# Gates of two blocks in two neighbouring PSUM banks, with one tanh for both, and four changes of order

### What is the reference?

```python
h = modulate(rms_norm(x, g_mix), shift, scale)
ux, uy, uf, ug = split_in_cols(h @ w_in)
xc = depthwise_conv(ux, conv_w, conv_b)              # context and latent
r = sigmoid(xc_head @ w_a + b_a)                     # per head and direction
i = sigmoid(xc_head @ w_x + b_x)
log_a = -8 * r * softplus(-lam)
a, b = exp(log_a), sqrt(1 - exp(2 * log_a)) * (i * xc)
y_lru = linear_scan(a, b, forward) + linear_scan(a, b, backward)
y_a = (y_lru * gelu(uy)) @ w_lru_out
y_b = fft2(uf).real @ w_f_out                        # positions x channels
x = x + gt1 * ((sigmoid(g1) * y_a + sigmoid(g2) * y_b) @ w_out)
x = x + gt2 * (relu(modulate(rms_norm(x, g_mlp)) @ w1) ** 2 @ w2)
return rms_norm(x, g_final)
```

### Which lines change?

Banks 0 to 3 become two tensors of 1024 columns (`wide`), each of two neighbouring banks. A head's gates come in three units, the context block alone and the latent blocks two by two; each unit fills both tensors, and one tanh reads each. There is one pair of them, so a unit waits for the tanh of the unit just before it. Four changes of order go with it. First, the convolution of head 0 is evicted by ScalarE instead of DVE, and all channel transforms come inside the loop at head 0. Second, the last sequence transforms and two `gate2` blocks of head 0 stand between projection blocks. Third, the modulation pieces have other places (`MODS`), and a piece goes ahead of `uy` 7 in the ring. Fourth, the second half of `gate1(3)` is put behind `lru_out(2)`.

```diff
-ZC = ((0,), (1,), (2, 3), (4, 5), (6, 7))
-ZX = ((8, 9), (10, 11), (12, 13), (14, 15), ())
-MODS = ((0, 0, 1), (1, 1, 1), (1, 1, 1), (1, 1, 1), (1, 1, 1), (1, 1, 1), (0, 0, 0), (0, 0, 0))
+ZX = ((0, 1, 2), (3, 4, 5), (6, 7, 8, 9), (10, 11, 12), (13, 14, 15))
+UNIT = ((0,), (1, 2), (3, 4))
+MODS = ((0, 0, 1), (1, 1, 1), (1, 1, 0), (1, 1, 0), (1, 1, 0), (1, 1, 0), (1, 1, 1), (1, 0, 0))
...
-    banks = [nc.alloc_psum_tensor("bank%d" % i, [128, 512], F32) for i in range(8)]
+    wide = [nc.alloc_psum_tensor("wide%d" % i, [128, 1024], F32) for i in range(2)]
+    banks = [wide[i // 2][:, 512 * (i % 2):512 * (i % 2) + 512] for i in range(4)]
+    banks += [nc.alloc_psum_tensor("bank%d" % i, [128, 512], F32) for i in range(4, 8)]
...
     # TensorE
-        def gates(h, d, b):
-            p = 10 * h + 5 * d + b
...
+        def gates(h, d, u):
+
+            p = 6 * h + 3 * d + u
             for q in range(2):
-                if p >= 2:
-                    e.wait_ge(a_g, 2 * (p - 2) + q + 1)
-                e.matmul(banks[2 * (p % 2) + q][:, 0:n], lhsT=wgt[:, 2 * q + d, :], rhs=xc[h % 2][:, XOFF[b]:XOFF[b] + n],
-                         start=True, stop=True).then_inc(pe_g, 1)
+                if p > 0:
+                    e.wait_ge(a_g, 2 * (p - 1) + q + 1)
+                for i, b in enumerate(UNIT[u]):
+                    n = BLEN[b]
...
+                    ins = e.matmul(wide[q][:, 512 * i:512 * i + n], lhsT=wgt[:, 2 * q + d, :],
+                                   rhs=xc[h % 2][:, XOFF[b]:XOFF[b] + n], start=True, stop=True)
+                ins.then_inc(pe_g, 1)
...
             conv(0, b)
-            for n in ZC[b]:
-                chan_dft(n)
+        e.wait_ge(v_fold, 16)
         for h in range(8):
-            for b in range(5):
-                gates(h, 0, b)
...
+            for u in range(3):
+                gates(h, 0, u)
+                for b in UNIT[u]:
+                    if h == 0:
+                        in_x(1, b)
+                        for n in ZX[b]:
+                            chan_dft(n)
+                    elif b < 4:
+                        in_y(h - 1, b)
...
-                    if h == 0 and b % 2 == 1:
-                        seq_dft(6 + b // 2)
+                    if h == 0 and 1 <= b < 3:
+                        seq_dft(5 + b)
+                    if h == 0 and b == 2:
+                        seq_middle()
+                        e.wait_ge(a_ny, 1)
+                        e.wait_ge(v_yf, 16)
+                        gate2(0, 0)
+                        gate2(0, 1)
...
-        gate1(3, range(8))
+        gate1(3, range(4))
         out_proj(1)
         lru_out(2)
+        gate1(3, range(4, 8))
...
     # ScalarE
-            e.activation(out=thr[d][:, do:do + n], in_=banks[2 * (p % 2)][:, 0:n], func=AF.Tanh, scale=0.5,
+            e.activation(out=thr[d][:, do:do + n], in_=wide[0][:, 0:n], func=AF.Tanh, scale=0.5,
...
     # DVE
         quad(0)
+        quad(1)
         for b in range(5):
-            conv_out(0, b)
...
+            if b == 0:
+                e.wait_ge(v_f, 10)
             x_out(1, b)
-            if b == 1:
-                quad(3)
+            if b < 2:
+                quad(2 + b)
```

More of the change, by code:

```diff
@@ L275, in build_program @@
         piece4("uy", h - 1)
+        piece_mod(h, 0)
         if h == 7:
             piece4("uy", 7)
-        piece_mod(h, 0)
         if h == 6:
@@ L483, in seq_middle @@
             ins.then_inc(pe_ny, 1)
-        def gates(h, d, b):
-            p = 10 * h + 5 * d + b
[L487 to L491, removed]
-            for q in range(2):
-                if p >= 2:
-                    e.wait_ge(a_g, 2 * (p - 2) + q + 1)
-                e.matmul(banks[2 * (p % 2) + q][:, 0:n], lhsT=wgt[:, 2 * q + d, :], rhs=xc[h % 2][:, XOFF[b]:XOFF[b] + n],
-                         start=True, stop=True).then_inc(pe_g, 1)
+        def gates(h, d, u):
+            p = 6 * h + 3 * d + u
+            for q in range(2):
+                if p > 0:
+                    e.wait_ge(a_g, 2 * (p - 1) + q + 1)
+                for i, b in enumerate(UNIT[u]):
+                    n = BLEN[b]
+                    if d == 0 and q == 0:
+                        e.wait_ge(v_f, 10 * h + 5 + b + 1)
+                        if b == 0:
+                            e.wait_ge(d_wgt, 16 * (h + 1))
+                    ins = e.matmul(wide[q][:, 512 * i:512 * i + n], lhsT=wgt[:, 2 * q + d, :],
+                                   rhs=xc[h % 2][:, XOFF[b]:XOFF[b] + n], start=True, stop=True)
+                ins.then_inc(pe_g, 1)
         def bank_for(kind, i):
@@ L552, in gate1 @@
                 elif i == 2:
-                    e.wait_ge(a_g, 160)
+                    e.wait_ge(a_g, 96)
                 elif i == 0:
@@ L696, in pe_prog @@
                     four_out(5, b)
-            for b in range(5):
-                gates(h, 1, b)
-                if b < 4:
+            for u in range(3):
+                gates(h, 1, u)
+                for b in UNIT[u]:
+                    if b == 4:
+                        continue
                     if h == 0:
@@ L715, in pe_prog @@
             if h == 0:
[L716 to L720, removed]
+                gate2(0, 2)
+                gate2(0, 3)
             if h == 7:
@@ L811, in x_out, with conv_out @@
             e.activation(out=dst, in_=banks[4 + b % 2][:, 0:CT if b == 4 else 512], func=AF.Identity).then_inc(v_f, 1)
+        def conv_out(h, b):
+            i = 10 * h + 5 + b
+            n = BLEN[b]
+            cb = vecs[:, V_CB + h:V_CB + h + 1]
+            bank = banks[4 + i % 2]
+            e.wait_ge(pe_f, i + 1)
+            ins = e.activation(out=xc[h % 2][:, XOFF[b]:XOFF[b] + n], in_=bank[:, 0:n], func=AF.Identity, bias=cb)
+            if b == 0:
+                ins = e.activation(out=xc[h % 2][:, TL:TL + n], in_=bank[:, 0:n], func=AF.Identity, bias=cb)
+            ins.then_inc(v_f, 1)
         def z_out(n):
@@ L817, in z_out, with gates @@
                          func=AF.Identity).then_inc(a_z, 1)
-        def gates(h, d, b):
+        def gates(h, d, u):
             col = d * 8 + h
-            if h > 0 and b == 0:
+            if h > 0 and u == 0:
                 e.wait_ge(v_bt, 2 * (h - 1) + d + 1)
-            n = BLEN[b]
-            do = DOFF[d][b]
-            p = 10 * h + 5 * d + b
+            do = DOFF[d][UNIT[u][0]]
+            n = CT if u == 0 else 1024
+            p = 6 * h + 3 * d + u
             e.wait_ge(pe_g, 2 * p + 1)
-            e.activation(out=thr[d][:, do:do + n], in_=banks[2 * (p % 2)][:, 0:n], func=AF.Tanh, scale=0.5,
+            e.activation(out=thr[d][:, do:do + n], in_=wide[0][:, 0:n], func=AF.Tanh, scale=0.5,
                          bias=hv[:, HBA + col:HBA + col + 1]).then_inc(a_g, 1)
             e.wait_ge(pe_g, 2 * p + 2)
-            e.activation(out=thi[d][:, do:do + n], in_=banks[2 * (p % 2) + 1][:, 0:n], func=AF.Tanh, scale=0.5,
+            e.activation(out=thi[d][:, do:do + n], in_=wide[1][:, 0:n], func=AF.Tanh, scale=0.5,
                          bias=hv[:, HBX + col:HBX + col + 1]).then_inc(a_g, 1)
@@ L836, in decay @@
                 e.wait_ge(v_h, 2 * (h - 1) + d + 1)
-            e.wait_ge(a_g, 20 * h + 10 * d + 10)
+            e.wait_ge(a_g, 12 * h + 6 * d + 6)
             e.activation(out=aa[d][:], in_=thr[d][:], func=AF.Exp, scale=hv[:, HCS + col:HCS + col + 1],
@@ L972, in act_prog @@
         x_out(4)
-        for n in range(0, 8, 2):
-            z_out(n)
+        for b in range(5):
+            conv_out(0, b)
         def p_out(n):
@@ L982, in act_prog @@
         for h in range(8):
[L983 to L988, removed]
+            for u in range(3):
+                gates(h, 0, u)
+                for b in UNIT[u]:
+                    if h > 0 and b < 4:
+                        gelu(h - 1, b)
+                    elif h == 0:
+                        for n in ZX[b]:
+                            if n % 2 == 0:
+                                z_out(n)
             if h == 0:
@@ L998, in act_prog @@
                 p_out(1)
[L999 to L1006, removed]
+            for u in range(3):
+                gates(h, 1, u)
+                for b in UNIT[u]:
+                    if b < 4 and h == 0:
+                        p_out(2 + b)
+                    elif b < 4 and h < 7:
+                        gate2(h, b)
+                    elif b < 4:
+                        gelu(7, b)
             if h == 7:
@@ L1045, in act_prog @@
             if b == 0:
-                gate1(3, range(3, 8))
+                gate1(3, (3,))
+            if b == 1:
+                gate1(3, range(4, 8))
         squares2(3)
@@ L1395, in vec_prog @@
                     x_out(h + 2, b)
-                if h == 0 and b == 3:
+                if h == 0 and b == 2:
                     y_four(7)
@@ L1465, in load_gates @@
             if h > 0:
-                e.wait_ge(pe_g, 20 * h)
+                e.wait_ge(pe_g, 12 * h)
```

(2 more changed lines are left out.)

### Where does the old version spend its time?

How to read it: one execution, slowest core, us unless ns; L and a number is a source line. 1 busy time by engine, 2 the same in 40 slices (tenths; PEclk the granted TensorE clock), 3 DMA queues, 4 the chain that set the end, 5 groups by cost and what they waited for, 6 DMA issues and landing times.

```text
span 1068.1 us, 14811 instructions; the slowest of 8 cores (1061.8 to 1068.1 us)
## 1 busy us (share of the span) xinstructions
PE 979.3 (92%) x5070; PEld 470.0 (44%) x5070; DVE 550.2 (52%) x754; ACT 496.7 (47%) x679; POOL 166.1 (16%) x166
## 2 busy tenths in 40 slices
PE   2588798999999889999997999999999999999996
PEld 0234433444444434344443444444444444444685
DVE  5588665677887787634477742124211421223224
ACT  3375464988898898713433453003310331023211
POOL 4101110533552300107314010000000000000000
PEclk9689899999999999999999999999999999999998
DMA  9973012454536323593245989902020102001202
GB/s 227 186 201 76 17 15 41 58 86 70 74 57 97 46 29 46 80 225 136 80 159 101 201 176 161 214 16 79 1 80 1 60 20 79 1 1 79 80 1 80
DMA packets 23098, 91.75 MB, mean 86 GB/s; under 512 B 2545, under 2 KB 7282, under 8 KB 15986
## 3 DMA queue, kind: packets, MB, share of 16 engines
q0 software_dynamic: 12960, 45.09, 27.4%
q1 hardware_dynamic: 10066, 45.71, 12.4%
HBM read 119.11 MB, written 16.78 MB: 127 GB/s over the span
## 4 chain that ended last, share of the span: by engine, by line
PE 77%; DVE 7%; DMA 7%; issue 5%; ACT 2%; POOL 2%; DVEq 0%; SPq 0%; ACTq 0%; POOLq 0%
PE bank L629 21%; PE bank L612 21%; PE bank L529 5%; PE bank L587 5%; PE bank L510 4%; PE bank L557 3%; PE bank L425 3%; DMA wma<-wma 3%; PE bank L495 3%; PE bank L437 2%; PE bank L406 2%; PE bank L574 2%; PE bank L518 2%; DMA xb<-x 1%; DMA wg_s<-wg 1%
## 5 line engine op out<-in xcount | busy, mean ns | idle before, releaser
L629 PE MATMUL bank<-hid,w_s 128*128 128x512 bf16 (+1 forms) x1280 | 222.5, 336 | 0.0
L612 PE MATMUL bank<-hT,w_s 128*128 128x512 bf16 x1024 | 222.3, 379 | 0.0
L629 PEld LDWEIGHTS bank<-hid,w_s 128*128 128x128 bf16 x1280 | 125.2, 98 | 96.7
L612 PEld LDWEIGHTS bank<-hT,w_s 128*128 128x128 bf16 x1024 | 100.2, 98 | 122.2 <-issue 2.3
L910 ACT ACTIVATE hid<-bank 128x512 bf16<-128x512 f32 x128 | 76.4, 597 | 133.3 <-PE bank L612 133.2
L1271 DVE TENSOR_TENSOR hid<-hid 128x512 bf16<-128x512 bf16 x128 | 53.6, 425 | 141.4 <-ACT hid L910 141.3
L1491 POOL TENSOR_SCALAR dg<-identf_s,vecs 128x128 bf16<-128x128 f32 x32 | 74.0, 2323 | 40.2 <-PE bank L437 40.2
L510 PE MATMUL bank<-hT,wg_s 128*128 128x512 bf16 x256 | 61.5, 387 | 4.8 <-ACT g2b L860 3.9
L587 PE MATMUL bank<-mg,wout_s 128*128 128x512 bf16 x256 | 58.2, 387 | 7.0 <-DVE xp L1246 4.4
L557 PE MATMUL bank<-hT,wg_s 128*128 128x512 bf16 x256 | 56.5, 379 | 3.2 <-ACT g L876 1.9
L425 PE MATMUL bank<-hT,wx 128*128 128x512 bf16 x256 | 57.7, 379 | 0.0
(11 more groups left out here) (165 smaller groups left out, 1249.1 us busy)
## 6 DMA issues: line engine op xcount, KB each, us to landing
w_s<-w POOLq DMA_DIRECT2D x16, 1024.0 KB, 29.0
xb<-x SPq DMA_DIRECT2D x8, 1024.0 KB, 12.0
wmb_s<-wmb POOLq DMA_DIRECT2D x16, 512.0 KB, 7.4
xp<-x SPq DMA_DIRECT2D x8, 1024.0 KB, 9.3
x_scr<-xp SPq DMA_DIRECT2D x8, 1024.0 KB, 9.8
wma<-wma POOLq DMA_DIRECT2D x4, 1024.0 KB, 20.4
x2a<-x_scr SPq DMA_DIRECT2D x4, 1024.0 KB, 6.2
x2b<-x_scr SPq DMA_DIRECT2D x4, 1024.0 KB, 8.8
```

The source lines that it names most:

```text
L612: ins = e.matmul(banks[W1B[i % 4]][:], lhsT=w1[:, ff, k, :], rhs=hT[:, b, k, :], start=k == 0, stop=k == 7)
L629: ins = e.matmul(banks[W2B[i % 3]][:, 0:cs.stop - cs.start], lhsT=w2[:, j, f, :], rhs=hid[:, f, cs], start=f == 0, stop=f == 31)
```

### How fast was the old version?

| | before |
|---|---|
| median of 3 runs | 1070.24 us |
| lowest, highest run | 1068.86, 1190.07 us |
| the profiled execution | 1069.67 us |
| its span, the slowest core (4) | 1068.1 us |
| TensorE (PE) busy | 979.3 us, 92% |
| VectorE (DVE) busy | 550.2 us, 52% |
| ScalarE (ACT) busy | 496.7 us, 47% |
| GpSimd (POOL) busy | 166.1 us, 16% |

### Did it help?

The changed kernel's median over six executions is 1095.32 us (1081.64 to 1223.92), against 1070.24 us before. The profiled execution took 1086.6 us.

The account below looks back on a forecast made before the run. The prediction took TensorE to bound the kernel, busy 979.3 of 1068.1 us. From 1070.2 us it took 13.5 us of shortened waits and added 9 us of new tanh waits: about 1066 us, 1054 to 1080 in 8 of 10 cases.

Parts of the forecast that it names:

- ScalarE's saved time (about 14 us) is not on the path: Head loop: 64 fewer tanh instructions free about 14 us of ScalarE, which TensorE, hardly waiting for ScalarE there, cannot use.
- The second unit of a head waits for the first unit's tanh, 1.3 us in each of seven heads, +9 us: Head loop gates: one projection block of 1.9 us, instead of two, covers the first tanh; new TensorE waiting, +9 us.
- The changes of order give back 13.5 us: TensorE's waits for folds, gate 2, last-block merge and modulation pieces shrink by 5, 3, 2.5 and 3.0 us; together about -13.5 us.
- the 11 us forecast for the folds, gate 2 and the modulation pieces: TensorE waits saved: some 5 of 6.2 us for folds, 3 of 3.9 for head 0's gate 2, all 3.0 for modulation.
- Holding back four gate-1 blocks saves 2.5 us: At the last block's merge: four gate-1 blocks held back fill TensorE's wait, saving 2.5 of 4.4 us.

### Why was the prediction wrong?

The prediction was 1066 us with a range of 1054 to 1080 us and hardly any difference; the kernel became 1.4% slower, 1081.64 to 1087.77 us. **The main cause is the lost second pair of banks**: with one pair TensorE waits 11.0 us, on every core, for the first tanh of a head. Putting the two pairs back in the changed kernel took 10.0 us off the head loop (425.9 to 415.9 us); the gates alone, put into the kernel before, added 8.0 us to its median core. The prediction had priced this loss at 9 us, about right; what failed is the 13.5 us of gains that it set against it.

*ScalarE's saved time (about 14 us) is not on the path.* Right. The tanh of both gates cost 104.9 us before (52.2 + 52.7) and 86.1 us after on core 4 (32 of each gate at 1.111 us, 32 of 256 columns at 0.467 us), 19 us less, and the kernel is slower. The Trainium skill, page "Perfetto Trace Analysis", section "Optimizing Scalar/DVE Operations", says that grouping into larger operations can raise throughput if the engine is saturated. The trace agrees on the cost of an instruction (1.111 us for 1024 columns, 2 x 0.705 for two halves), and shows that here the condition did not hold: ScalarE was busy 46% of the span and waited 16.2 us for DVE in four heads.

*The second unit of a head waits for the first unit's tanh, 1.3 us in each of seven heads, +9 us.* The mechanism was right and the size a little low. The wait came in five heads, 1.54 to 2.25 us each, with two small ones in the other direction, 11.0 us in all. In two heads of core 4 the granted clock was then 0.57 and 0.61 over 4 us, and the next unit came 1.7 us later than elsewhere; the prediction had no term for this. With the gates alone, put into the kernel before, the third unit came 4.3 us after the second in every head from 1 on, on every core; this may be why they cost 8.0 us there and 12.3 us on the median core beside the changes of order (1063.5 against 1075.8), which was not tested. That it is the lost cover, the work in front of the second unit, was shown: with one more projection block in front of the second unit, and the tanh and the pair as they were, the loop ended 8.9 us sooner. The page "Perfetto Trace Analysis" of the Trainium skill, section "Matmuls", has independent matmul groups rotate through different banks so that eviction of one overlaps the next. The traces agree, with 0.8 us of waits for the tanh where the changed kernel has two pairs again and 11.0 us with one.

*The changes of order give back 13.5 us.* This is the step that failed. I summed parts of four waits as if each were time of its own; TensorE waited elsewhere instead. The 6.2 us that the channel transforms waited for the folds (`uo`) went, but the same transforms' waits for evictions of Z rose from 2.2 to 4.3 + 2.0 us, and a Fourier product now waits 2.5 us for an eviction. The modulation weights' 3.0 us of waiting did go. Of the 11 us forecast for the folds, gate 2 and the modulation pieces, these three changes of order, with the gates and gate 1 as before, gave 3.4 us on the median core (1063.0 against 1066.4); the fourth, the held-back gate-1 blocks, took about 2.3 us. So the -13.5 us came out as about -1 us.

*Holding back four gate-1 blocks saves 2.5 us.* Wrong in sign. The output projection's waits fell (4.4 to 0.9 us for the residual), but gate 1 waited 8.0 us for ScalarE, which works in program order and had three modulations, each behind DVE, and a table load of 1.28 us ahead of the tanh; the sixteen matmuls behind the wait then took 5.39 us instead of 3.6, at a granted clock of 0.66 (core 4). With gate 1 whole again the stretch to the MLP took 2.9 us less; with the split kept and the tanh moved up on ScalarE alone, it took 9.9 us less. So the term's size and sign were set by where the consumer stood in ScalarE's order, which the prediction did not look at.

The sum on the median core, as the mean of the executions: +12.3 us for the gates beside the other changes (1075.8 against 1063.5 us; the loop alone shows 10.0), about +2.3 us for the split (1075.8 against 1073.5 us), -3.4 us for the rest, some 11 us. Measured were 11.4 us (1075.8 against 1064.4 us), and 9.8 us in the two profiled executions (1075.0 against 1065.2 us). The terms come from executions on more than one chip, whose median cores differ by 2.0 us for the kernel before, so no more than their rough sizes count. The rest of the 1.4% lies on the slowest core, 4.3, 11.6 and 12.7 us above the median core in three executions of the changed kernel. Before was 2.4 to 6.7 us above in eleven executions on one chip and 2.5 to 11.4 us in eighteen on another, so whether the change makes this more frequent stays open; it was not tested. One instance, of 7.1 us, is seen in the trace (below).

### What carries over to other kernels?

A second buffer is worth the time by which it puts off the moment when the writer needs the first one back: find the place where the reader starts late (here behind another engine's product and a table load), count the work that the writer has in front of it, and compare the two. When buffers are merged to make instructions longer, work can be moved in front of the tight place to pay for it. Work that is put into a wait helps only if its consumer, on an engine that works in order, is moved up too; and waits of one engine are not a sum of gains, as the next wait takes over.

### What did the runs show that was not expected?

On the slowest core one addition of DVE took 6.10 us instead of 0.68, while GpSimd was adding in SBUF. Timeline of core 2 of the changed kernel, GpSimd's and DVE's rows:

```profile
486.29 17.83 POOL L1475 TENSOR_TENSOR xp<-xp,pos 128x512 f32<-128x512 f32 x16 [32.92 <-DMA xp<-x]
...
498.57 6.10 DVE L1285 TENSOR_TENSOR acc<-acc,sq 128x512 f32<-128x512 f32 x1
504.59 0.74 DVE L1274 SCALAR_TENSOR_TENSOR xp<-wide,hv,xp 128x512 f32<-128x512 f32 x1
505.25 0.68 DVE L1285 TENSOR_TENSOR acc<-acc,sq 128x512 f32<-128x512 f32 x1
```

DVE is free again about when GpSimd's sixteen additions end (486.29 + 17.83 = 504.12), and the output projection on TensorE waited 4.3 us for it. In the 6 us after (504 to 510 us) the granted clock was 0.52 on this core and 1.00 on core 1, and core 2's lag behind core 1 grew by 7.1 us from the first `lru_out` to the second (464.8 - 461.1 = 3.7 us, then 513.4 - 502.6 = 10.8 us). The other seven cores' longest addition of this line was 1.6 us or less. The Trainium skill, page "SBUF — State Buffer", section "Who interferes with whom", says that a DVE instruction with two SBUF inputs contends with a GpSimd instruction that reads SBUF, through a port that one holds exclusively. This trace agrees: during the same additions three DVE instructions that read one of their two tensors from PSUM (L1274) took their usual 0.75 us. The wait lasted over several of GpSimd's additions, which took 1.1 us each in the mean (17.83 / 16). Additions of 4.1 to 4.9 us were seen on one to three cores of five of the six other kernels that were run too; in the profile before the longest was 2.8 us.

A milder form is in the kernel before and in the changed one alike: DVE's scaling of the norm (`xn`, L1293 in the changed kernel, two inputs in SBUF) took 0.68 us by itself and 1.53 to 1.76 us while GpSimd was adding (core 4). Three of these slow ones stand ahead of the modulations that gate 1 waited for in the changed kernel.

On core 4 a wait of 2.25 us was followed by the lower clock level in two heads and not in three others with waits of 1.54 to 2.25 us; the rows do not tell the cases apart by the length of the wait.
